# Second attention layer: value columns and output-projection blocks between the heads instead of filler matmuls

**Profiler page.** The page is one execution under the profiler, slowest core; times in us unless marked ns, Lnnn a source line. Parts: engine busy times, 40 slices in busy tenths (PEclk is TensorE's granted clock), DMA queues, the critical chain, the costliest instruction groups (busy, mean ns, idle before and its releaser), DMA issues.

```text
span 1474.9 us, 18529 instructions
## 1 busy us (share of the span) xinstructions
PE 1432.3 (97%) x6694; PEld 1176.6 (80%) x6694; DVE 1159.5 (79%) x1035; ACT 943.0 (64%) x817; POOL 72.6 (5%) x100
## 2 busy tenths in 40 slices
PE   7999999999998899999999999999999999999996
PEld 6867888887876777888888888888888888888874
DVE  5576455567765689888888889888888898898896
ACT  6644543434454467777777777777777777777773
POOL 0300100000023100000000000000000000001000
PEclk9999999999999999999999999999999999999998
DMA  9603655554505469999999999999999999999992
GB/s 337 222 1 115 229 178 193 198 173 150 191 30 202 168 246 349 368 377 397 371 363 419 358 356 408 374 363 396 373 369 381 395 368 362 416 360 384 421 367 84
DMA packets 141053, 435.39 MB, mean 295 GB/s; under 512 B 9008, under 2 KB 13520, under 8 KB 141008
## 3 DMA queue, kind: packets, MB, share of 16 engines
q1 hardware_dynamic: 133552, 419.33, 76.5%
q0 software_dynamic: 3200, 11.54, 2.0%
q10 hardware_dynamic: 4256, 3.92, 0.8%
HBM read 426.89 MB, written 7.87 MB: 295 GB/s over the span
## 4 chain that ended last, share of the span: by engine, by line
PE 85%; issue 8%; DVE 3%; ACT 1%; DMA 1%; POOL 1%; DVEq 0%; POOLq 0%; SPq 0%; ACTq 0%
PE ps L1563 78%; PE ps L1577 1%; PE ps L1932 1%; PE ps L1738 1%; DVE wlo L1464 1%; DMA raw<-w_in_even 1%; PE ps L1720 1%; DMA outputs<-y_f 0%; PE ps L1693 0%; PE ps L1593 0%; POOL share L953 0%; PE ps L1939 0%; PE ps L1772 0%; PE ps L1698 0%; DVE wlo L975 0%
## 5 line engine op out<-in xcount | busy, mean ns | idle before, releaser
L1464 DVE TENSOR_TENSOR wlo<-raw,whi 128x2048 fp32r<-128x2048 f32 x330 | 751.1, 2290 | 109.3 <-ACT whi L760 107.5
L760 ACT ACTIVATE whi<-raw 128x2048 fp32r<-128x2048 f32 x330 | 630.4, 1918 | 204.8 <-PE ps L1563 202.8
L1563 PE MATMUL ps<-whi,xghi 128*128 128x512 f32 x896 | 355.2, 396 | 4.8 <-DVE wlo L1464 4.2
L1563 PE MATMUL ps<-whi,xglo 128*128 128x512 f32 x896 | 349.9, 391 | 0.0
L1563 PE MATMUL ps<-wlo,xghi 128*128 128x512 f32 x896 | 349.6, 390 | 0.0
L1563 PEld LDWEIGHTS ps<-whi,xghi 128*128 128x128 f32 x896 | 168.7, 188 | 46.0 <-DVE wlo L1464 11.9
L1563 PEld LDWEIGHTS ps<-whi,xglo 128*128 128x128 f32 x896 | 168.5, 188 | 35.8
L1563 PEld LDWEIGHTS ps<-wlo,xghi 128*128 128x128 f32 x896 | 168.9, 188 | 33.3
L1563 PE MATMUL ps<-whi,hehi 128*128 128x512 f32 x448 | 176.0, 393 | 1.7 <-DVE wlo L1464 1.6
L1563 PE MATMUL ps<-whi,helo 128*128 128x512 f32 x448 | 174.5, 390 | 0.0
L1563 PE MATMUL ps<-wlo,hehi 128*128 128x512 f32 x448 | 174.4, 389 | 0.0
(11 more groups left out here) (292 smaller groups left out, 1215.3 us busy)
## 6 DMA issues: line engine op xcount, KB each, us to landing
raw<-w_gu_moe SPq DMA_DIRECT2D x221, 1024.0 KB, 7.1
raw<-w_down_moe SPq DMA_DIRECT2D x112, 1024.0 KB, 7.6
raw<-w_gu_dense SPq DMA_DIRECT2D x22, 1024.0 KB, 5.1
raw<-w_in_odd SPq DMA_DIRECT2D x12, 1024.0 KB, 5.0
raw<-w_down_dense SPq DMA_DIRECT2D x11, 1024.0 KB, 5.0
raw<-w_in_even SPq DMA_DIRECT2D x6, 1024.0 KB, 14.0
raw<-w_out_even SPq DMA_DIRECT2D x4, 1024.0 KB, 7.6
raw<-w_out_odd SPq DMA_DIRECT2D x4, 1024.0 KB, 5.5
```

What stands on the lines that cost most here:

```text
L760: nc.scalar.activation(whi[n % SPLIT][:, :], src[:, :], ACT.Copy).then_inc(s_hi, 1)
L1464: dve.tensor_tensor(wlo[n % SPLIT][:, :], src[:, :], whi[n % SPLIT][:, :].bitcast(F), ALU.subtract).then_inc(s_lo, 1)
L1563: last = pe.matmul(out, left[l], right[r], start=start and i == 0, stop=stop and i == 2)
```

**Starting point.**

- time, median of 3 runs: 1476.98 us (1474.39 to 1482.86)
- the profiled execution: 1476.62 us, its span 1474.9 us, mean granted TensorE clock 0.991
- busy, share of the span: TensorE 97%, its weight loads 80%, VectorE 79%, ScalarE 64%
- chain that ended last, by engine: TensorE 85%, issue 8%, VectorE 3%, ScalarE 1%, DMA 1%
- last v column group of the second layer (TensorE): 395.6 to 406.2 us
- heads of the second layer: 407 to 447 us
- output projection: 448.1 to 472.7 us
- first matmul of the experts: 498.6 us

**Task.**

```python
# odd layer
qkv = hn @ w_in_odd[i]                      # 1024 x 3072
qc, kc, vc = heads of qkv                   # 8 heads, 128 columns each
out_c = diff_attention(qc, kc, vc, ...)     # per head: p1, p2 = two masked softmaxes
                                            # a = p1 - lam * p2;  o = a @ v;  rms_norm(o) * (1 - lambda_init)
h = h + from_heads(out_c) @ w_out_odd[i]    # 1024 x 1024
h = h + moe_swiglu(rms_norm(h, ...), ...)
# even layer, group A
sc = einsum(qc, kb) * (dh ** -0.5) + bias
p = masked_softmax(sc, valid)               # subtracts the maximum of each row
```

**Patch.**

- The last v column group (`in1`, c = 5) is no longer finished before the heads. Its 16 pieces of 3 matmuls each are issued between the heads: 6 before the first, then 3, 3, 2, 2 (`V1_PIECES`). ScalarE copies it out at head 4.
- The k transposes stand between the two halves of column group c = 4; the scores of the first two heads follow that group.
- The filler matmuls of the second attention layer are gone (8 before the first head, 1 before and 3 behind the transposes of a head); in the first layer the filler stays.
- The output projection is cut into blocks of 6 matmuls by head: blocks 0 to 2 of column group 0 stand between heads 5, 6 and 7, the others follow behind the last head, both column groups by turns. The order in which the four tiles of `w_out_odd` are loaded and split changes with it, and three of their splits stand between the heads' steps on ScalarE and VectorE. The split of the second expert tile on VectorE moves behind the residual additions.
- The transposed probabilities and the heads' outputs have one PSUM bank each (4 and 5) in place of two each.
- In group A of the first layer the scale is folded into the left operand, and one `tensor_tensor_reduce` adds the bias and takes the maximum, where two instructions and a wait stood.

```diff
-WARM_FIRST, WARM_PROBS, WARM_T = 8, (0, 1), 3
+WARM_FIRST, WARM_T = 8, 3
...
-        for c in range(6):
-            plan_columns("in1", c, c % 2)
+        for c in range(5):
+            plan_columns("in1", c, (c + 1) % 2)
             if c == 2:
                 plan_heads("qC", 4)
             if c == 4:
                 plan_heads("kC", 4)
         before_units1 = list(uses)
-        plan_columns("out1", 0, 0)
-        plan_columns("out1", 1, 1)
+        plan_columns("in1", 5, 3)
+        plan_columns("out1", 0, 3)
+        plan_columns("out1", 1, 0)
...
+        V1_PIECES = (6, 3, 3, 2, 2)
+        V1_COPIED = 4
+
+        PT_BANK, OUT_BANK = 4, 5
+
+        def headT_bank(hd):
+
+            if hd < C_HEADS - 3:
+                return ps[:, OUT_BANK, S:2 * S]
+            return ps[:, (PT_BANK, 2, 3)[hd - (C_HEADS - 3)], 0:S]
...
-            for c in range(2):
-                for b in range(2):
-                    load(T_OUT1 + 2 * c + b, (4, CH), w_out1[:, 4 * b:4 * b + 4, c * CH:(c + 1) * CH])
+            for b in range(2):
+                for c in range(2):
+                    load(T_OUT1 + 2 * b + c, (4, CH), w_out1[:, 4 * b:4 * b + 4,
...
-            upto(T_IN1 + 11)
+            upto(T_IN1 + 10)
+            heads_hi("kC", kC[0], 4)
             act.wait_ge(s_used, T_IN1 + 10)
             act.wait_ge(s_rstd, RSTD[MIX1])
             for t in range(TT):
                 copy_out(("in1", 4, t), vC[:, t, 0:CH], scale=scale_of(MIX1, t))
-            heads_hi("kC", kC[0], 4)
-            upto(T_IN1 + 13)
-            act.wait_ge(s_used, T_IN1 + 12)
-            for t in range(TT):
-                copy_out(("in1", 5, t), vC[:, t, CH:2 * CH], scale=scale_of(MIX1, t))
+            upto(T_OUT1)
             exponentials(UNITS0)
             for i in range(C_HEADS + 1):
                 u = UNITS0 + i
                 if u + 1 < UNITS:
                     exponentials(u + 1)
+                if i == V1_COPIED:
+                    act.wait_ge(s_used, T_IN1 + 12)
+                    for t in range(TT):
+                        copy_out(("in1", 5, t), vC[:, t, CH:2 * CH], scale=scale_of(MIX1, t))
                 if u < UNITS:
                     probs_out(u, diffT)
+                if 3 <= i < C_HEADS:
+                    act.wait_ge(s_of, u + 1)
+                    nc.scalar.activation(xhi[:, i - 3, :], headT_bank(i - 3), ACT.Copy).then_inc(c_hi, 1)
+                if i == 1:
+                    upto(T_OUT1 + 1)
+                if i == 5:
+                    upto(T_OUT1 + 2)
...
-                if i >= 4:
-                    nc.scalar.activation(xhi[:, i - 4, :], ps[:, 6 + (u - 1) % 2, S:2 * S], ACT.Copy).then_inc(c_hi, 1)
-            for i, n in enumerate((2, 1)):
-                act.wait_ge(c_t, i + 1)
-                nc.scalar.activation(xhi[:, C_HEADS - 3 + 2 * i:C_HEADS - 3 + 2 * i + n, :].rearrange("p k s -> p (k s)"),
-                                     ps[:, 4 + i, 0:n * S], ACT.Copy).then_inc(c_hi, 1)
+            for hd in range(C_HEADS - 3, C_HEADS):
+                act.wait_ge(c_t, hd - (C_HEADS - 3) + 1)
+                nc.scalar.activation(xhi[:, hd, :], headT_bank(hd), ACT.Copy).then_inc(c_hi, 1)
+                if hd == C_HEADS - 3:
+                    upto(T_OUT1 + 3)
...
+                    if name == "qA":
+                        dve.scalar_tensor_tensor(dst[1][:, 2 * g:2 * g + 2, :].rearrange("p k s -> p (k s)"), bank((name, g)), A_SCALE,
+                                                 dst[0][:, 2 * g:2 * g + 2, :].rearrange("p k s -> p (k s)").bitcast(F),
+                                                 ALU.mult, ALU.subtract).then_inc(free[use[(name, g)][0]], 1)
+                        continue
...
-                    for (c0, c1) in ((0, 128), (128, 384)):
+                    for t, (c0, c1) in enumerate(((0, 128), (128, 384))):
                         n = c1 - c0
-                        step(dve.scalar_tensor_tensor(biased[u % 2][:, c0:c1], ps[:, 2 * (u % 2), c0:c1], A_SCALE,
-                                                      bias[:, u, n - 1::-1], ALU.mult, ALU.add))
-                    settle()
+                        step(dve.tensor_tensor_reduce(out=biased[u % 2][:, c0:c1], in0=ps[:, 2 * (u % 2), c0:c1],
+                                                      in1=bias[:, u, n - 1::-1], scale=1.0, scalar=LOWEST,
+                                                      op0=ALU.add, op1=ALU.max, accum_out=mx[:, u, t:t + 1]))
                 maps = 1 if u < UNITS0 else 2
-                for m in range(maps):
+                for m in range(maps if u >= A_HEADS else 0):
                     for t, (c0, c1) in enumerate(((0, 128), (128, 384))):
                         col = 2 * m + t
-                        src = biased[u % 2][:, c0:c1] if u < A_HEADS else ps[:, 2 * (u % 2) + m, c0:c1]
-                        step(dve.reduce_max(mx[:, u, col:col + 1], src, AX.X))
+                        step(dve.reduce_max(mx[:, u, col:col + 1], ps[:, 2 * (u % 2) + m, c0:c1], AX.X))
...
+                if i == 1:
+                    upto(T_OUT1 + 1)
+                if i == 5:
+                    upto(T_OUT1 + 2)
                 if u < UNITS:
+                    if i >= 3:
+                        dve.wait_ge(c_hi, i - 2)
                     dve.wait_ge(s_of, u + 1)
                     dve.tensor_copy(xn[:, :, i * C_DV:(i + 1) * C_DV],
-                                    ps[:, 6 + u % 2, 0:2 * C_DV].rearrange("p (t d) -> p t d", t=TT)).then_inc(s_mix, 1)
+                                    ps[:, OUT_BANK, 0:2 * C_DV].rearrange("p (t d) -> p t d", t=TT)).then_inc(s_mix, 1)
+                    if i >= 3:
+                        dve.tensor_tensor(xlo[:, i - 3, :], headT_bank(i - 3), xhi[:, i - 3, :].bitcast(F),
+                                          ALU.subtract).then_inc(c_lo, 1)
                 if 0 <= i - 1 < C_HEADS:
                     dve.wait_ge(s_sqc, i)
                     mean(SUBLN + i - 1, TT, C_DV, C_HEADS).then_inc(s_ms, 1)
-                if 0 <= i - 4 < C_HEADS - 3:
-                    dve.wait_ge(c_hi, i - 3)
-                    dve.tensor_tensor(xlo[:, i - 4, :], ps[:, 6 + (u - 1) % 2, S:2 * S], xhi[:, i - 4, :].bitcast(F),
-                                      ALU.subtract).then_inc(c_lo, 1)
-            for i, n in enumerate((2, 1)):
-                dve.wait_ge(c_hi, C_HEADS - 2 + i)
-                blocks = slice(C_HEADS - 3 + 2 * i, C_HEADS - 3 + 2 * i + n)
-                dve.tensor_tensor(xlo[:, blocks, :].rearrange("p k s -> p (k s)"), ps[:, 4 + i, 0:n * S],
-                                  xhi[:, blocks, :].rearrange("p k s -> p (k s)").bitcast(F), ALU.subtract).then_inc(c_lo, 1)
-            upto(T_OUT1 + 3)
-            dve.wait_ge(s_used, T_OUT1 + 2)
+            for hd in range(C_HEADS - 3, C_HEADS):
+                dve.wait_ge(c_hi, hd + 1)
+                dve.tensor_tensor(xlo[:, hd, :], headT_bank(hd), xhi[:, hd, :].bitcast(F), ALU.subtract).then_inc(c_lo, 1)
+                if hd == C_HEADS - 3:
+                    upto(T_OUT1 + 3)
+            upto(T_MOE)
+            dve.wait_ge(out1_full, 1)
             add_columns("out1", 0)
-            upto(T_MOE + 1)
             dve.wait_ge(s_used, T_OUT1 + 4)
             add_columns("out1", 1)
+            upto(T_MOE + 1)
...
             def unit(u, src, value, ready, count, last_unit):
                 idle = 4 + (u + 1) % 2
-                if u in (0, UNITS0):
+                if u == 0:
                     keep_warm(WARM_FIRST, idle)
                 if u + 2 < last_unit:
                     scores(u + 2)
-                keep_warm(WARM_PROBS[u > UNITS0], idle)
                 pe.wait_ge(ready, count)
                 if u >= 2:
                     pe.wait_ge(s_pT, u - 1)
                 last.then_inc(s_ptf, 1)
                 if u:
                     keep_warm(WARM_T, idle)
-                if u < UNITS0 + 3:
-                    pe.wait_ge(s_pT, u + 1)
+                pe.wait_ge(s_pT, u + 1)
                 if u >= 2:
                     pe.wait_ge(s_mix, u - 1)
-                if u >= UNITS0 + 3:
-                    if u >= UNITS0 + 5:
-                        pe.wait_ge(c_lo, u - UNITS0 - 4)
-                    headT(u - UNITS0 - 3, 6 + u % 2, S)
-                    pe.wait_ge(s_pT, u + 1)
-                out = ps[:, 6 + u % 2, :]
-                dst = probsT if u < UNITS0 else diffT
-
-                if u < UNITS0:
-                    out = out[64 * (u % 2):64 * (u % 2) + 64, :]
-                    pe.matmul(out[:, 0:S], value(0), dst[u % 2][:, 0:S], start=True, stop=False)
-                    pe.matmul(out[:, P:S], value(1), dst[u % 2][:, S:S + P], start=False, stop=True).then_inc(s_of, 1)
-                    return
-                pe.matmul(out[:, 0:C_DV], dst[u % 2][:, 0:P], value(0), start=True, stop=True)
-                pe.matmul(out[:, C_DV:2 * C_DV], dst[u % 2][:, P:2 * P], value(0), start=True, stop=False)
```

(147 more changed lines are left out.)

**Effect.** The kernel needs nearly the same time, 0.31% more.

The changed kernel takes 1482.76 us (median of 18 executions, 1476.65 to 1485.83) against 1476.76 us for the kernel before beside it (18 executions): the ratio is 1.0031, 95% interval 1.0017 to 1.0045. It is slower by 0.3%, less than the 0.5% that counts as a step here, where 9.5 us less had been forecast.

The account below looks back on a forecast made before the run. TensorE was taken to bound the kernel where the change acts. Projection ending 11 us earlier, 2 us lost at the router, 0.5 us gained by fusing: 11 - 2 + 0.5 = 9.5 us less, 1467.5 us, between 1461 and 1474 us.

Parts of the forecast that it names:

- filler matmuls of 10.8 us: Second attention layer's heads: about 10.8 us of filler go from TensorE, 8 matmuls, 7 times one and 8 times three.
- heads 0 to 3 last 5.3, 5.3, 4.6 and 4.8 us: Second attention layer: predicted lengths of the first four heads, with their value pieces or blocks.
- 2 us of loss at the router: Behind the projection: both column groups end together, so the second expert tile's split delays the router's left operand; 2 us lost.
- The experts keep what the stages ahead of them win or lose: Expert stage: it runs at TensorE's pace and keeps the gain made before it.
- The merged instruction for bias and maximum: First layer: fused bias and maximum gives 0 to 1 us, as TensorE is the busy engine there too; 0.5 in the sum.
- 2 us for new waits: Heads to output projection: 2 us of new waits, from splits between heads on VectorE and ScalarE and single PSUM banks.
- the clock was only a rival: Heads: without filler the clock halves for much of 45 us, splits delay heads 2 us; about 1479 us, no chance of its own.
- what was counted as 8.6: Start of the second attention layer: four score maps 4.6 us and six value pieces 4.0 us.

**Why the forecast of 9.5 us less was wrong, and the time rose by 0.3%.**

**The main cause.** The change puts weight splits on ScalarE and VectorE ahead of work that TensorE needs sooner, and TensorE stands waiting; and it takes out the filler that kept TensorE's clock up. The order is the larger part: with the same blocks, no filler, one output-projection column group finished before the other, the second expert tile split beside the second group and one more split moved behind the heads, the kernel took 1471.08 us, ratio 0.9941 (0.9917 to 0.9966), against 1.0031 (1.0017 to 1.0045) for the change as made.

**What was right.** The forecast counted TensorE's work from the first scores of the second attention layer on: filler matmuls of 10.8 us go, value columns and output-projection blocks take their place, heads 0 to 3 last 5.3, 5.3, 4.6 and 4.8 us. They lasted 5.4, 5.4, 4.7 and 4.9 us (406.0 to 426.5 us). It put 2 us of loss at the router, because the second expert tile is split only behind the projection: from the end of the projection to the router's choice it took 18.0 us against 15.9, with TensorE waiting 2.0 us behind that split. The experts keep what the stages ahead of them win or lose: from their first matmul to the end the changed kernel took 974.1 us, the kernel before 976.3 us. The merged instruction for bias and maximum was put at 0 to 1 us; alone it measured 0.2% (0.03 to 0.36%) less, of which about 0.6 us is there at equal clock. On VectorE it takes 0.35 us, as long as each of the two that it replaces.

**The step that failed first: 2 us for new waits up to the end of the projection.** From the first scores to the end of the output projection the forecast counted 64.9 us, and the stage would have ended at 460.5 us. It took 77.5 us and ended at 471.6. The waits that were counted at 2 us are 1.3 us in head 4, 2.8 us in head 6 and 4.4 us in the middle of the output projection, 8.5 us in all. The two longer ones have a weight split of 1.9 + 2.3 us on ScalarE and VectorE directly ahead of them, taken in program order before something that TensorE needs sooner. The longest was overlooked: the alternation of the two column groups makes the first block of the second half wait for both tiles' splits, and the second of these starts only at 454.5 us, behind the copy of head 5's transposed output. With one column group finished before the other behind the heads, and the second expert tile split beside the second group, the kernel took 1474.67 us, ratio 0.9964 (0.9940 to 0.9988).

**The step that failed second: the clock was only a rival.** The forecast treated the filler as mere time on the busiest engine. Its strongest counter-case named the clock, with a stage that ends no earlier than before, and it is real, though it bit behind the heads more than in them: with the 39 filler matmuls taken out of the kernel before and nothing else changed the time rose to 1487.26 us, ratio 1.0078 (1.0054 to 1.0101), with the granted clock at 0.50 from 409 to 454 us. The change fills heads 0 to 3 and 5 with dense work, and in the profiled execution heads 0 to 5 run at full clock, but between 385 and 505 us it is at half for 27 us where the kernel before has 7. In the profiled execution 3.3 us are lost in the first value pieces (11.9 us for what was counted as 8.6) and up to 1.7 us each behind the waits in head 6 and in the projection. At the gather and the experts' start 14 us at half clock, against 3.4 us before, cost 4.4 more: from the router's choice to the experts it took 14.4 us against 10.0. With filler put only into the changed kernel's waits its time fell to 1476.70 us, ratio 1.0003 (0.9986 to 1.0021), and two of the stretches went.

**How the two share it.** The executions of each kernel line up by their mean granted clock: the changed kernel took 1476.65 us at 0.989 and 1485.83 us at 0.983. (0.006 of some 1480 us is 9 us, and the two lie 9.2 us apart.) At the same 0.988 it took 1477.2 to 1478.4 us and the kernel before 1479.9 to 1480.8 us. So at equal clock the change wins about 2.7 us of the expected 9.5, and about 7 went into the waits. Its middle clock is 0.984; that of the kernel before was 0.991 and 0.989 in two other sets of executions (none is on record for those beside the changed kernel). At 9.2 us for 0.006 that is 8 to 11 us more, so the estimate is a loss of 5 to 8 us, around the 6.0 us between the medians. This split is worked out from the clocks, which are given to a thousandth (1.5 us), and not timed by one experiment. The two are not independent either: with the splits in the better order and no filler at all the middle clock rose from 0.984 to 0.988, so a part of the lower clock follows the waits themselves. With the waits taken out and filler in those that remain the kernel took 1467.24 us, ratio 0.9924 (0.9894 to 0.9954), about the saving that the forecast had expected of the change.

**What the clock did ahead of its falls.** Three of the four falls in the changed kernel came as a wait of TensorE ended: at 441.8 us behind 2.8 us in head 6, at 458.9 us behind 4.4 us in the projection and at 489.6 us behind 3.3 us for the router's choice. In the page TensorE: Matmul & The Clock Gate of the Trainium skill, Part 1, the lower of the two levels is the one of the idle engine. These three falls agree with it. The traces do not bear out that an idle engine is needed: without filler TensorE was busy 33.38 of 35 us and stayed at 0.50 (it had fallen behind a wait of 3.2 us), and in the changed kernel the clock fell at 397.5 us behind 20 us without a pause.

**Filler in heads 0 to 5.** The changed order gives every PSUM bank (PSUM is the memory that TensorE writes to) of these heads to real work, so a filler matmul there would have to wait for a bank. The page PSUM — Partial Sum Buffer of the Trainium skill, on bank collisions, has it that two engines must not use one bank of the same partitions at once. No run here tried that.

**What stays open.** Why the half-clock stretch at the experts' start lasts 3.4 us in one kernel and 14 us in another, after the same matmuls, no run shows. Nor is the first fall, at 395 to 411 us by kernel and in every kernel within some 10 us of the first scores, prevented by any of them.

**What to carry to other kernels.**

When independent work is moved between dependent steps to replace filler, lay out the order of all engines, not only of the busiest: a split or copy put into a gap of the busy engine delays whatever stands behind it on its own engine, here by 2 to 4 us each. Give a block that needs one tile no wait for two, and finish one output before the next where its consumer can start on it. Price filler by a run without it before calling it waste: here 10.8 us of filler kept 44 us from running at half clock. Where executions spread with the granted clock, compare two kernels at the same clock as well as by their medians.

**What the runs showed of the hardware that was not expected.**

- A busy TensorE can stay at half clock: 33.38 of 35 us busy at a granted clock of 0.50, in heads made of matmuls of 128 and 256 columns, half of them on 64 rows. It rose at 453.6 us, while TensorE went through the last heads' products and transposes, and fell again at 457 us.
- The mean granted clock and the time go together from execution to execution of one and the same kernel: 1473.68 us at 0.993 and 1482.96 us at 0.986 for the kernel before.
- Matmuls of 512 columns start 0.43 us apart at half clock and 0.23 us apart at full clock. A stretch at half clock costs half its length only where TensorE has work throughout.
- An addition with a running maximum in one VectorE instruction took 282 to 425 ns for 128 and 256 columns, the scaled addition that it replaces 283 to 424 ns. A read of the maximum of 83 ns follows it, in place of a reduction of 285 to 409 ns.
